# Positions spread by a multiplication, softplus series on GpSimd, 1 - a^2 by a square, and identity multiplications in the norms' idle stretches

## The chip, the cores and the metric

One core of one Trainium2 chip. The metric is the device time of one execution in microseconds (us); it is the median of three runs where several are told of. The profile is of one execution.

## The reference, cut to what matters

Two layers over 256 tokens of width 1024. Each layer is a token mixer (retention with rotary angles, causal pooling, a gated linear recurrence), a layer norm, a mixture of 64 experts with top-8 routing and a shared expert, and a second layer norm. The change touches the rotary angles, the recurrence's decay, and what TensorE does around the norms.

```python
def rope_tables(positions):
    half = RET_DH // 2
    inv = ROPE_BASE ** (-jnp.arange(half, dtype=jnp.float32) / half)
    ang = positions.astype(jnp.float32)[:, None] * inv[None, :]
    return jnp.cos(ang), jnp.sin(ang)
...
    log_a = RG_C * r * jax.nn.log_sigmoid(lam.astype(f32))
    a = jnp.exp(log_a)
    b = jnp.sqrt(-jnp.expm1(2.0 * log_a)) * (i * conv)
    _, h = lax.associative_scan(_lin_comb, (a, b), axis=1)
...
        x = layer_norm(ALPHA * x + m, ln1_g[l], ln1_b[l])
        f = moe_ffn(x.reshape(B * S, D), router_w[l], ...)
        x = layer_norm(ALPHA * x + f, ln2_g[l], ln2_b[l])
```

## The kernel before, in words

Each engine has a program of its own, written out by hand, and the engines meet at semaphores. Nothing plans the order: an engine's order is the order of the lines in its block (sync, L321; tensor, L457; scalar, L811; gpsimd, L1009; vector, L1086). All four compute engines walk the same loop over the two layers.

**Weight pieces.** The mixer's weights come in 72 pieces of 128x1024 per layer, in a ring of four. SP loads a piece into `raw` (`piece`, L327), ACT rounds it to `whi` (`hi_part`, L816), and GpSimd (even pieces) or DVE (odd pieces) forms the rest `wlo = raw - whi` (`lo_part`, L313; its line is L318). TensorE (PE) multiplies in three products, lo by hi, hi by lo and hi by hi (`split3`, L459, lines L461 to L463): 24 multiplications of 256 columns for a piece of a projection. SP loads a piece only once the wlo of the piece four before it is done, and ACT rounds one only once PE has used the piece four before it.

**Start of a layer.** PE turns x by 16 transposes (`turn_x`, L511; line L519), ACT rounds the result (`xs_hi`), DVE forms the rest (`xs_lo`, L1188), and then the projections run: pieces 0 to 11 for pooling and recurrence, 12 to 19 for queries and keys, then values, gates and the rest. Ahead of the first layer DVE runs a prologue (L1107 to L1150): it waits for lambda, for the positions (both by ACT's DMA queue, the positions copied to all 128 partitions, lambda read element by element) and forms the angles with their range reduction, then the softplus of lambda by a series of 16 steps (`log_step`, L1116, L1139 to L1148), each of which waits for the one before. The series handles 128x8 elements, both layers at once. SP's small loads, those of `rows` and others (L348 to L361), stand between weight pieces 3 and 4.

**GpSimd in the projections** (L1017 to L1049): the even wlo parts, and between them the pooling sums of 13 single steps, each waited for (`step`, L1024): L1032 behind piece 8, L1034 to L1036 behind piece 10, L1038 to L1041 behind piece 12, then pieces 14, 16, 18 and 20.

**DVE in the projections** (L1193 to L1238): odd wlo parts, copies out of the accumulators (L1196, L1221), the convolution in 16 taps (`conv_tap`, L1207; L1211 and L1214) and the rotary products (L1233 to L1238).

**The recurrence's root.** ACT forms a = exp(-x) (L869) and u = tanh(x) (L872) of x = 8 r softplus; DVE forms 1/(1 + u) by an addition (L1271) and a reciprocal of 128x1024 (L1273), and multiplies by u (L1274); ACT takes the root of twice that (L896). Behind the reciprocal in DVE's order stand the pooling branch's rest (L1278), a gate (L1281) and `decay(2)`, `decay(3)` (L1254), the masks of the last two heads' scores, for which PE waits at L569.

**The norms.** Norm 1 goes tile by tile (`tile_norm`, L1155); PE turns each tile once it is done (`turn_x(l, xt2_ps, (7, 12))`, L641) and then runs the router (L648). Norm 2 (`norm`, L1167) follows the last expert's additions (`add`, L744; L1532 on DVE), and PE's next work is the turn of x in the next layer.

Of the kernel before, what the change touches and what calls it, by code (L numbers as in the profile page):

```python
# [22 lines left out]
F32 = mybir.dt.float32  # L23
R32 = mybir.dt.float32r
I32 = mybir.dt.int32
ALU = mybir.AluOpType
# [24 lines left out]
SOFTPLUS_STEPS = 16  # L51
# [71 lines left out]
def trunk(nc, x, positions, tables, w_in, gate_b, w_branch, w_out, pool_w, pool_scale, rg_conv_w, rg_conv_b,  # L123
          rg_wa, rg_ba, rg_wx, rg_bx, rg_lambda, ln1_g, ln1_b, router_w, router_bias, exp_w1, exp_w3, exp_w2,
          sh_w1, sh_w3, sh_w2, ln2_g, ln2_b, out):
    with ExitStack() as ctx:
# [48 lines left out]
        pos_i = at("pos_i", [S], I32, r1 + 6 * UNIT)  # L175
        ang = at("ang", [S], F32, r1 + 6 * UNIT + S * 4)
# [22 lines left out]
        recip_u = at("recip_u", [H, S], F32, place[0] - 2 * UNIT)  # L199
# [61 lines left out]

        pos_in, first_in, x_in, tab_in = plain("pos_in"), plain("first_in"), [plain("x_in0"), plain("x_in1")], plain("tab_in")
        rows_ps, start_dve = sig("rows_ps", 1), plain("start_dve")
        rope, rope_act, lam_in, softplus, softplus_act = plain("rope"), sig("rope_act", 2), plain("lam_in"), plain("softplus"), plain("softplus_act")
        raw_in = [sig(f"raw_in{i}", 16 * N_PIECES // RING) for i in range(RING)]
        hi_done = sig("hi_done", N_PIECES)
        lo_even, lo_odd = sig("lo_even", N_PIECES // 2, 1), sig("lo_odd", N_PIECES // 2, 1)
        used = sig("used", N_PIECES, RING)
# [7 lines left out]
        ri_ps, r_done, i_done, a_done, u_done = sig("ri_ps", 2), sig("r_done", 4), sig("i_done", 4), sig("a_done", 4), sig("u_done", 4)  # L276
        lru, lru_root = sig("lru", 10), sig("lru_root", 1)
# [34 lines left out]

        def lo_part(eng, vec, l, a, n=0, i=0):  # L313
# [8 lines left out]
        def _(sp):  # L322
# [17 lines left out]
            with sp.Fori(0, DEPTH) as l:  # L340
# [6 lines left out]
                sp.wait_ge(start_dve, 3)  # L347
# [110 lines left out]
        def _(pe):  # L458
# [52 lines left out]
            def turn_x(l, done, normed):  # L511

                for t in range(T):
# [3 lines left out]
                    for kk in range(4):  # L517
# [3 lines left out]
                        if t == T - 1:  # L521
                            mm.then_inc(done.sem, 1)

# [5 lines left out]
            pe.reg_mov(fours, 0)  # L529
            with pe.Fori(0, DEPTH) as l:  # L530
                turn_x(l, xt_ps, (-2, 0))
                pe.wait_ge(xs_lo_done.sem, xs_lo_done(l, 2))
                wide(l, 0, 0, second=lambda: pe.wait_ge(xs_lo_done.sem, xs_lo_done(l, 4)))
# [107 lines left out]
                turn_x(l, xt2_ps, (7, 12))  # L641
# [162 lines left out]
                for i in range(1, 4):  # L804
                    pe.wait_ge(y_lo_done, 16 * b_last + 13 + i)
                    mm = add(i)
                    if i > 1:
                        mm.then_inc(added[i - 2], 1)


        @block.scalar  # L811
        def _(act):
# [11 lines left out]
            act.dma_start(pos_i[:], positions.unsqueeze(0).to_broadcast([P, S])).then_inc(pos_in, 16)  # L824
# [735 lines left out]
```

## Time and profile before

| | |
|---|---|
| median of three runs | 1509.08 us (1508.49 to 1509.78) |
| the profiled execution's own time | 1511.47 us |
| its span, first to last instruction | 1509.7 us |
| busy share of the span: PE, DVE, ACT, POOL | 96%, 42%, 28%, 18% |
| mean granted TensorE clock | 0.985 |

In the rows below PE is TensorE's multiplications and PEld its weight loads, DVE is VectorE, ACT ScalarE, POOL GpSimd and SP the engine that asks for most transfers. L12 is line 12 of the kernel before. Times count from the first instruction. An arrow in square brackets names what ended the idle time ahead of an instruction.

### The profile page before, as it was taken

The page shows a single profiled execution, that of the slowest core. Times are in us where ns is not written, and L with a number is a line of the kernel's source. Part 1 is how long each engine was busy: PE and PEld are TensorE (multiplying, and loading weights), DVE is VectorE, ACT ScalarE, POOL GpSimd, SP SyncE. Part 2 cuts the span into 40 slices and gives each one's busy share as a digit, 9 for nine tenths or more (in the row PEclk, how much of TensorE's full clock was granted, in tenths as well). Part 3 has the DMA queues.
Part 4 walks back from the last instruction along what each step waited for, and adds up shares of the span by engine and source line. Part 5 has one row for each costly group of instructions (what it writes and reads, how often), then busy time and mean ns, then how long its engine had stood idle before and what let it go on. Part 6 is the DMA issues. An engine that isn't in the chain of part 4 may idle for free.

```text
span 1509.7 us, 22501 instructions
## 1 busy us (share of the span) xinstructions
PE 1450.8 (96%) x8538; PEld 940.8 (62%) x8538; DVE 631.4 (42%) x938; ACT 428.4 (28%) x612; POOL 264.9 (18%) x173
## 2 busy tenths in 40 slices
PE   5999999999999999999989999989999999999996
PEld 5998997554454455445479899965455445445543
DVE  5886645332223223222369775462223222322324
ACT  3465543021112112111243655521112111211211
POOL 2662442100000000000046434410000000000000
PEclk9999999999999999999989999999999999999998
DMA  7656675689999999999676567648999999999993
GB/s 243 228 170 209 217 258 223 265 353 420 420 421 421 421 421 421 421 420 419 244 229 203 179 198 240 220 195 334 399 420 419 421 421 421 421 421 420 421 419 124
DMA packets 132659, 495.93 MB, mean 329 GB/s; under 512 B 7160, under 2 KB 76136, under 8 KB 82920
## 3 DMA queue, kind: packets, MB, share of 16 engines
q1 hardware_dynamic: 131256, 494.03, 83.4%
q8 instruction: 44, 0.72, 0.2%
q0 software_dynamic: 144, 0.79, 0.1%
q10 hardware_dynamic: 1184, 0.14, 0.1%
q14 instruction: 31, 0.25, 0.1%
HBM read 493.88 MB, written 1.05 MB: 328 GB/s over the span
## 4 chain that ended last, share of the span: by engine, by line
PE 90%; DVE 5%; issue 2%; ACT 1%; DMA 0%; DVEq 0%; ACTq 0%
PE bank L715 29%; PE bank L725 15%; PE bank L697 8%; PE bank L749 8%; PE bank L461 8%; PE bank L462 8%; PE bank L463 8%; PE bank L654 1%; PE bank L681 1%; PE bank L735 1%; DVE recip_u L1273 1%; PE bank L740 1%; PE bank L648 1%; ACT whi L814 1%; DMA lam<-in_rg_lambda_dram 0%
## 5 line engine op out<-in xcount | busy, mean ns | idle before, releaser
L715 PE MATMUL bank<-weights,xg 128*64 128x512 f32 x2048 | 445.0, 592 | 0.0
L715 PEld LDWEIGHTS bank<-weights,xg 128*64 128x64 f32 x2048 | 146.9, 137 | 291.5 <-issue 291.2
L461 PE MATMUL bank<-xs_hi,wlo 128*128 128x256 f32 x768 | 220.1, 287 | 15.2 <-DVE xs_lo L1188 13.0
L318 POOL TENSOR_TENSOR wlo<-raw,whi 128x1024 fp32r<-128x1024 f32 x72 | 179.3, 2491 | 277.8 <-ACT whi L814 277.2
L725 PE MATMUL bank<-weights,m_ht 128*64 128x512 f32 x1024 | 227.2, 595 | 0.7 <-ACT m_ht L968 0.7
L462 PE MATMUL bank<-xs_lo,whi 128*128 128x256 f32 x768 | 216.2, 282 | 0.0
L463 PE MATMUL bank<-xs_hi,whi 128*128 128x256 f32 x768 | 216.1, 281 | 0.0
L814 ACT ACTIVATE whi<-raw 128x1024 fp32r<-128x1024 f32 x144 | 150.6, 1059 | 166.4 <-PE bank L463 125.9
L1080 POOL TENSOR_TENSOR pick_w<-pick,weight 128x256 f32<-128x256 f32 x64 | 37.9, 613 | 854.6 <-PE bank L740 838.0
L1489 DVE TENSOR_TENSOR m_t<-bank,m_sg 128x256 f32<-128x256 f32 x64 | 27.2, 425 | 354.3 <-ACT m_sg L964 354.3
L1484 DVE SCALAR_TENSOR_TENSOR y_lo<-bank,slot_gate,y_hi 128x512 fp32r<-128x512 f32 x128 | 96.1, 751 | 166.6 <-ACT y_hi L972 166.6
L461 PEld LDWEIGHTS bank<-xs_hi,wlo 128*128 128x128 f32 x768 | 146.1, 190 | 18.5 <-issue 13.9
L318 DVE TENSOR_TENSOR wlo<-raw,whi 128x1024 fp32r<-128x1024 f32 x72 | 114.4, 1590 | 98.1 <-ACT whi L814 97.9
L725 PEld LDWEIGHTS bank<-weights,m_ht 128*64 128x64 f32 x1024 | 71.1, 137 | 132.0 <-issue 127.5
L462 PEld LDWEIGHTS bank<-xs_lo,whi 128*128 128x128 f32 x768 | 146.0, 190 | 1.5 <-issue 1.5
L463 PEld LDWEIGHTS bank<-xs_hi,whi 128*128 128x128 f32 x768 | 145.8, 190 | 0.0
L964 ACT ACTIVATE m_sg<-bank 128x256 f32<-128x256 f32 x64 | 24.6, 385 | 405.6 <-PE bank L715 405.6
L972 ACT ACTIVATE y_hi<-bank,slot_gate 128x512 fp32r<-128x512 f32 x128 | 88.0, 687 | 144.1 <-PE bank L725 144.1
L697 PE MATMUL bank<-pick,xs_lo 128*128 128x256 f32 x512 | 126.9, 287 | 0.0
L697 PE MATMUL bank<-pick,xs_hi 128*128 128x256 f32 x512 | 123.9, 281 | 0.0
L1475 DVE COPY xg<-bank 128x512 f32<-128x512 f32 x64 | 44.3, 692 | 153.3 <-PE bank L697 153.3
L749 PE MATMUL bank<-y_lo,pick_t 128*128 128x512 f32 x256 | 103.6, 405 | 0.0
(231 smaller groups left out, 1707.5 us busy)
## 6 DMA issues: line engine op xcount, KB each, us to landing
weights<-in_exp_w_dram SPq DMA_DIRECT2D x192, 2048.0 KB, 17.8
raw<-in_w_in_dram SPq DMA_DIRECT2D x104, 512.0 KB, 4.7
raw<-in_w_branch_dram SPq DMA_DIRECT2D x24, 512.0 KB, 4.0
raw<-in_w_out_dram SPq DMA_DIRECT2D x16, 512.0 KB, 3.7
shw<-in_sh_w_dram SPq DMA_DIRECT2D x6, 1024.0 KB, 5.0
lnp<-in_ln_g_dram SPq DMA_DIRECT2D x4, 512.0 KB, 6.4
lnp<-in_ln_b_dram SPq DMA_DIRECT2D x4, 512.0 KB, 7.9
x_tok<-in_x_dram SPq DMA_DIRECT2D x2, 512.0 KB, 5.6
```

The lines of the kernel that those rows point to most:

```text
L318: vec.tensor_tensor(wlo[:, s], raw[:, s], whi[:, s].bitcast(F32), ALU.subtract).then_inc(which.sem, 1)
L461: nc.tensor.matmul(o, a_lo, b_hi, start=start, stop=False, skip_group_check=True)
L462: nc.tensor.matmul(o, a_hi, b_lo, start=False, stop=False, skip_group_check=True)
L463: return nc.tensor.matmul(o, a_hi, b_hi, start=False, stop=stop, skip_group_check=True)
L697: mm = nc.tensor.matmul(o, lhs, pick[:, t].rearrange("p e c -> p (e c)"), start=t == 0 and part == 0, stop=t == 1 and part == 1)
L715: mm = nc.tensor.matmul(bank[UP_BANK[X]][64 * e:64 * e + 64, :], xg[:, k, (2 * X + e) * CAP:(2 * X + e + 1) * CAP], slots[n % SLOTS][:, :, ...
L725: mm = nc.tensor.matmul(bank[Y_BANK[i]][64 * e:64 * e + 64, :], m_ht[:, X, j, 64 * e:64 * e + 64], slots[n % SLOTS][:, X, e, j * D + half ...
L749: mm = nc.tensor.matmul(bank[2 * t + half][:, :], pick_t[:, X, t * P:(t + 1) * P], y[:, i], start=False, stop=False, skip_group_check=True)
L814: return nc.scalar.activation(o, i, ACT.Copy)
L972: nc.scalar.activation(y_hi[:, i], bank[Y_BANK[i]][:, :], ACT.Copy, scale=slot_gate[:, i // 2:i // 2 + 1]).then_inc(y_hi_done, 1)
L1475: v_.tensor_copy(xg[:, 2 * g:2 * g + 2].rearrange("p k s -> p (k s)"), bank[GATHER_BANK[g]][:, :]).then_inc(xg_dve, 1)
L1484: v_.scalar_tensor_tensor(y_lo[:, i], bank[Y_BANK[i]][:, :], slot_gate[:, i // 2:i // 2 + 1], y_hi[:, i].bitcast(F32), ALU.mult, ALU.subtr ...
```

## The change

- The positions are loaded as one row, turned to floats by DVE on one partition, and copied to all partitions by a multiplication with a row of ones. Lambda is loaded as eight rows and transposed by PE.
- The prologue keeps the first steps of the softplus (exponential, and the quotient z); the series in z^2 moves to GpSimd (`log_series`), in 20 single steps that are done anew in each layer, 8 behind the wlo of piece 10 and 12 behind that of piece 12. DVE's two scalings by 8 (`SP8`, `NSP8`) move from the second chunk to behind the last conv taps, where DVE now waits for the series.
- 1 - a^2 is formed as tanh(x) (1 + a^2): ACT squares a, DVE adds 1 and multiplies; the addition of u, the reciprocal and the factor 2 of the root go.
- The wlo of piece 0 is split in two halves, DVE's (`lo_first`, first thing in a layer) and GpSimd's.
- TensorE multiplies a tile by itself (`warm`, 128 columns, results unused): zeros ahead of the first layer; the identity between the two tiles of both turns of x (6 and 15 times), behind the turn at a layer's start (6) and behind the experts' last addition (31).
- GpSimd's load of the tables waits for weight piece 0 instead of the second half of x.

```diff
-SOFTPLUS_STEPS = 16
+WARM_FIRST, WARM_BETWEEN, WARM_TURNED, WARM_SUM = 15, 6, 6, 31
...
+        def lo_first(eng, vec, l, half):
+
+            eng.wait_ge(hi_done.sem, hi_done(l, 1))
+            k = slice(half * PB // 2, (half + 1) * PB // 2)
+            vec.tensor_tensor(wlo[:, 0, k], raw[:, 0, k], whi[:, 0, k].bitcast(F32), ALU.subtract).then_inc(((first_half, lo_even)[half]).sem, 1)
...
                 sp.dma_start(rw[:], router_w[l].rearrange("(q k) e -> q k e", k=KD)).then_inc(rw_in.sem, 16)
+                wait_alone(sp, first_half, l, 1)
                 for a in range(RING, P_QK):
...
+            def warm(n, tile, to=2):
+
+                for _ in range(n):
+                    nc.tensor.matmul(bank[to][:, 0:P], tile, tile, start=True, stop=True)
+
+            def turn_x(l, done, normed, between):
...
+                    if t == 0:
+                        warm(between, ident, 0)
...
+            pe.wait_ge(start_dve, 1)
+            warm(2, merged[:, 0, 0:P])
+            pe.wait_ge(pos_float, 1)
+            nc.tensor.matmul(bank[1][:, 0:S], one_row[0:1, :], pos_f[0:1, :], start=True, stop=True).then_inc(pos_ps, 1)
+            warm(3, merged[:, 0, 0:P])
+            pe.wait_ge(first_in, 16)
+            pe.wait_ge(lam_in, 16)
+            nc.tensor.transpose(bank[3][:, 0:DEPTH * H], lam_rows[0:DEPTH * H, :], ident[0:DEPTH * H, 0:DEPTH * H]).then_inc(lam_ps, 1)
             with pe.Fori(0, DEPTH) as l:
-                turn_x(l, xt_ps, (-2, 0))
+                turn_x(l, xt_ps, (-2, 0), WARM_BETWEEN)
+                warm(WARM_TURNED, ident)
                 pe.wait_ge(xs_lo_done.sem, xs_lo_done(l, 2))
+                pe.wait_ge(first_half.sem, first_half(l, 1))
...
-                turn_x(l, xt2_ps, (7, 12))
+                turn_x(l, xt2_ps, (7, 12), WARM_FIRST)
...
+                warm(WARM_SUM, ident, 4)
...
-            act.dma_start(pos_i[:], positions.unsqueeze(0).to_broadcast([P, S])).then_inc(pos_in, 16)
...
+            act.dma_start(pos_i[0:1, :], positions.unsqueeze(0)).then_inc(pos_in, 16)
+            act.dma_start(lam_rows[0:DEPTH * H, :], rg_lambda.rearrange("l (n c) -> (l n) c", c=P)).then_inc(lam_in, 16)
...
+                nc.scalar.activation(one_a2[:], ag[:], ACT.Square).then_inc(a2_done.sem, 1)
                 hi_part(l, P_G)
...
-                nc.scalar.activation(rg[:], rg[:], ACT.Sqrt, scale=2.0).then_inc(lru_root.sem, 1)
+                nc.scalar.activation(rg[:], rg[:], ACT.Sqrt).then_inc(lru_root.sem, 1)
...
+            def log_series(l, half):
...
+                if half == 0:
+                    pool.wait_ge(lam_part, 3)
+                    step(g.tensor_tensor(sq, z, z, ALU.mult))
+                    step(g.tensor_scalar(acc, sq, 1.0 / 17, None, ALU.mult))
+                for c in ((15, 13, 11), (9, 7, 5, 3))[half]:
+                    step(g.tensor_scalar(acc, acc, 1.0 / c, None, ALU.add))
+                    step(g.tensor_tensor(acc, acc, sq, ALU.mult))
+                if half == 1:
+                    step(g.tensor_scalar(acc, acc, 1.0, 2.0, ALU.add, ALU.mult))
+                    step(g.tensor_tensor(acc, acc, z, ALU.mult))
+                    step(g.tensor_scalar(sq, whole_lam, -1.0, 0.0, ALU.mult, ALU.max))
+                    g.tensor_tensor(sq, acc, sq, ALU.add).then_inc(softplus.sem, 1)
...
-            pool.wait_ge(x_in[1], 16)
+            pool.wait_ge(raw_in[0].sem, 16)
...
-                lo_part(pool, g, l, 0)
+                lo_first(pool, g, l, 1)
...
                 lo_part(pool, g, l, 10)
+                log_series(l, 0)
...
                 lo_part(pool, g, l, 12)
+                log_series(l, 1)
...
+                v_.tensor_copy(pos_f[0:1, :], pos_i[0:1, :]).then_inc(pos_float, 1)
+                dve.wait_ge(pos_ps, 1)
                 dve.wait_ge(first_in, 16)
-                step(v_.tensor_scalar(ang[:], ang[:], tb("freq"), None, ALU.mult))
+                step(v_.tensor_scalar(ang[:], bank[1][:, 0:S], tb("freq"), None, ALU.mult))
...
-                for c in (15, 13, 11, 9, 7, 5, 3):
-                    log_step(v_.scalar_tensor_tensor(lam_t[:, 3], lam_t[:, 3], 1.0 / c, lam_t[:, 2], ALU.add, ALU.mult))
...
             with dve.Fori(0, DEPTH) as l:
+                lo_first(dve, v_, l, 0)
...
+                dve.wait_ge(softplus.sem, softplus(l, 20))
+                v_.tensor_scalar(parl[:, SP8:SP8 + H], lam_t[:, 2, bass.ds(l * H, H)], RG_C, None, ALU.mult).then_inc(par_ready.sem, 1)
...
-                chain(v_.tensor_scalar(recip_u[:], rg[:], 1.0, None, ALU.add))
                 lo(l, P_G + 3)
-                chain(v_.reciprocal(recip_u[:], recip_u[:]))
-                chain(v_.scalar_tensor_tensor(rg[:], rg[:], 1e-34, recip_u[:], ALU.max, ALU.mult))
+                dve.wait_ge(a2_done.sem, a2_done(l, 1))
+                chain(v_.tensor_scalar(one_a2[:], one_a2[:], 1.0, None, ALU.add))
+                chain(v_.scalar_tensor_tensor(rg[:], rg[:], 1e-34, one_a2[:], ALU.max, ALU.mult))
```

## Rows read from the trace of the kernel before

**Rows 1.** The page: the span, and busy time with share and instructions by engine.

```profile
span 1509.7 us, 22501 instructions
PE 1450.8 (96%) x8538; PEld 940.8 (62%) x8538; DVE 631.4 (42%) x938; ACT 428.4 (28%) x612; POOL 264.9 (18%) x173
```

**Rows 2.** Waits of PE: line, who was waited for, us in total, times, longest.

```profile
PE bank L519 <- DVE x_tok L1181: 8.0, 2, 7.4
PE bank L569 <- DVE decayed L1254: 5.5, 2, 2.8
```

**Rows 3.** Timeline of the start: start, us, engine, line, operation [idle before <- releaser].

```profile
6.24 3.69 PE L519 MATMUL bank<-tab,x_tok 128*128 128x128 f32 x16 [6.24 <-DMA x_tok<-in_x_dram]
8.61 0.17 DVE L1123 SCALAR_TENSOR_TENSOR lam_t<-lam 128x8 f32<-128x8 f32 x1 [7.16 <-DMA lam<-in_rg_lambda_dram]
15.46 2.34 POOL L318 TENSOR_TENSOR wlo<-raw,whi 128x1024 fp32r<-128x1024 f32 x1 [1.49 <-ACT whi L814]
15.52 2.31 DVE L1142 TENSOR_TENSOR lam_t<-lam_t 128x8 f32<-128x8 f32 x1
20.16 2.48 DVE L1188 TENSOR_TENSOR xs_lo<-bank,xs_hi 128x512 fp32r<-128x512 f32 x4
21.68 0.58 PE L461 MATMUL bank<-xs_hi,wlo 128*128 128x256 f32 x1 [11.75 <-DVE xs_lo L1188]
```

**Rows 4.** Stretches: busy time (x instructions) by engine, PEclk, DMA share, GB/s.

```profile
core 0: us, PE busy (x) PEld busy (x) DVE busy (x) ACT busy (x) POOL busy (x), PEclk, DMA share, GB/s
4.00:21.30 17.30, 3.69 (x16) 3.14 (x16) 11.74 (x29) 7.53 (x11) 5.40 (x3) 1.00 1.08 344
21.70:24.40 2.70, 2.70 (x12) 2.70 (x13) 2.70 (x4) 0.00 (x0) 0.00 (x0) 1.00 0.00 0
117.00:120.10 3.10, 3.10 (x8) 1.51 (x6) 0.97 (x2) 2.60 (x3) 0.00 (x0) 0.50 0.64 233
250.90:256.70 5.80, 5.80 (x18) 3.70 (x19) 1.38 (x2) 2.48 (x3) 0.00 (x0) 0.50 1.02 428
769.00:778.00 9.00, 9.00 (x79) 9.00 (x78) 3.11 (x3) 2.13 (x2) 2.80 (x2) 1.00 1.10 340
```

**Rows 5.** Chain that ended last, two of its pieces: start, us, what.

```profile
104.17 6.55 DVE recip_u L1273
129.09 0.86 PE bank L609 x2
```

**Rows 6.** Timeline of PE at norm 1, and of ACT behind norm 2.

```profile
250.87 1.97 PE L519 MATMUL bank<-tab,x_tok 128*128 128x128 f32 x8 [3.68 <-DVE x_tok L1165]
774.83 1.07 ACT L814 ACTIVATE whi<-raw 128x1024 fp32r<-128x1024 f32 x1 [7.00 <-DMA raw<-in_w_in_dram]
```

**Rows 7.** Timeline of POOL, DVE and PE in the projections, layer 0, then layer 1.

```profile
46.98 1.46 POOL L1035 TENSOR_TENSOR pool_b<-pooled 128x762 f32<-128x762 f32 x1 [0.18 <-POOL pooled L1034]
48.60 0.96 POOL L1036 COPY pool_b<-pooled 128x6 f32<-128x6 f32 x1 [0.17 <-POOL pool_b L1035]
54.00 0.72 POOL L1040 TENSOR_TENSOR pool_b<-pooled 128x248 f32<-128x248 f32 x1 [0.18 <-POOL pooled L1039]
54.13 4.20 DVE L1214 SCALAR_TENSOR_TENSOR conv<-mix,parl,conv 128x255 f32<-128x255 f32 x4
54.89 0.19 POOL L1041 COPY pool_b<-pooled 128x8 f32<-128x8 f32 x1 [0.17 <-POOL pool_b L1040]
55.64 2.41 POOL L318 TENSOR_TENSOR wlo<-raw,whi 128x1024 fp32r<-128x1024 f32 x1 [0.56 <-ACT whi L814]
66.56 0.38 PE L461 MATMUL bank<-xs_hi,wlo 128*128 128x256 f32 x1 [0.94 <-DVE wlo L318]
797.88 2.40 POOL L318 TENSOR_TENSOR wlo<-raw,whi 128x1024 fp32r<-128x1024 f32 x1 [3.20 <-ACT whi L814]
804.43 4.96 POOL L318 TENSOR_TENSOR wlo<-raw,whi 128x1024 fp32r<-128x1024 f32 x2 [0.56 <-POOL pool_b L1041]
811.26 0.39 PE L461 MATMUL bank<-xs_hi,wlo 128*128 128x256 f32 x1 [1.21 <-DVE wlo L318]
```

More of the change, by code:

```diff
@@ L175, in trunk @@
         pos_i = at("pos_i", [S], I32, r1 + 6 * UNIT)
+        pos_f = at("pos_f", [S], F32, r1 + 6 * UNIT + 3 * S * 4)
+        lam_rows = at("lam_rows", [P], F32, r1 + 7 * UNIT)
+        one_row = at("one_row", [P], F32, r1 + 7 * UNIT + P * 4)
         ang = at("ang", [S], F32, r1 + 6 * UNIT + S * 4)
@@ L198, in trunk @@
         merged = keep("merged", [4, 2 * S])
-        recip_u = at("recip_u", [H, S], F32, place[0] - 2 * UNIT)
+        one_a2 = at("one_a2", [H, S], F32, place[0] - 2 * UNIT)
         br_hi = keep("br_hi", [2, KB, S], R32)
@@ L260, in sig @@
             return Signal(nc, ctx, name, n, credit)
+        lam_neg, lam_part, pos_float, pos_ps, lam_ps, lam_sb = plain("lam_neg"), plain("lam_part"), plain("pos_float"), plain("pos_ps"), plain("lam_ps"), plain("lam_sb")
         pos_in, first_in, x_in, tab_in = plain("pos_in"), plain("first_in"), [plain("x_in0"), plain("x_in1")], plain("tab_in")
         rows_ps, start_dve = sig("rows_ps", 1), plain("start_dve")
-        rope, rope_act, lam_in, softplus, softplus_act = plain("rope"), sig("rope_act", 2), plain("lam_in"), plain("softplus"), plain("softplus_act")
+        rope, rope_act, lam_in, softplus, softplus_act = plain("rope"), sig("rope_act", 2), plain("lam_in"), sig("softplus", 20), plain("softplus_act")
         raw_in = [sig(f"raw_in{i}", 16 * N_PIECES // RING) for i in range(RING)]
@@ L823, in _ @@
             act.sem_inc(table_loaded.sem, table_loaded.credit)
-            act.dma_start(pos_i[:], positions.unsqueeze(0).to_broadcast([P, S])).then_inc(pos_in, 16)
-            with nc.allow_non_contiguous_dma(reason="one value per partition"):
-                act.dma_start(lam[:], rg_lambda.rearrange("l (n c) -> c l n", c=P)).then_inc(lam_in, 16)
-            act.wait_ge(softplus, 1)
+            act.dma_start(pos_i[0:1, :], positions.unsqueeze(0)).then_inc(pos_in, 16)
+            act.dma_start(lam_rows[0:DEPTH * H, :], rg_lambda.rearrange("l (n c) -> (l n) c", c=P)).then_inc(lam_in, 16)
+            act.wait_ge(lam_neg, 1)
             nc.scalar.activation(lam_t[:, 1], lam_t[:, 0], ACT.Exp).then_inc(softplus_act, 1)
@@ L842, in _ @@
                     if a == 8:
-                        act.wait_ge(rope, 11)
+                        act.wait_ge(rope, 10)
                         for part in range(2):
@@ L1011, in _, with step @@
             g = nc.gpsimd
+            def log_series(l, half):
+                done = [8 * half]
+                def step(ins):
+                    done[0] += 1
+                    ins.then_inc(softplus.sem, 1)
+                    wait_alone(pool, softplus, l, done[0])
+                whole_lam = lam[:].rearrange("p l h -> p (l h)")
+                z, sq, acc = (lam_t[:, i] for i in (1, 2, 3))
+                if half == 0:
[10 more added lines that the diff above has]
+                    g.tensor_tensor(sq, acc, sq, ALU.add).then_inc(softplus.sem, 1)
             pool.sem_inc(lo_even.sem, lo_even.credit)
-            pool.wait_ge(x_in[1], 16)
+            pool.wait_ge(raw_in[0].sem, 16)
             pool.dma_start(tab[:, TAB_FIRST:], tables[:, TAB_FIRST:TAB_KEPT]).then_inc(tab_in, 16)
@@ L1102, in _ @@
                 dve.sem_inc(free.sem, free.credit)
+            v_.memset(one_row[0:1, :], 1.0)
+            v_.memset(merged[:, 0, 0:P], 0.0).then_inc(start_dve, 1)
+            v_.memset(rows[:], 0.0).then_inc(start_dve, 1)
             v_.memset(eps[:, 0:1], LN_EPS).then_inc(start_dve, 1)
             v_.memset(eps[:, 1:2], GN_EPS).then_inc(start_dve, 1)
-            v_.memset(rows[:], 0.0).then_inc(start_dve, 1)
             def prologue():
-                turn, log = [0], [0]
+                turn = [0]
                 def step(ins):
```

52 lines of the change are left out of this document (23 added, 29 removed).

## The prediction, made before the changed kernel was built or run

> **What bounds the kernel now.** I read the page first: TensorE (PE) is busy for 96% of a span of 1509.7 us [rows 1], so only a stage in which PE waits, or in which its clock is low, can give time back. Then PE's own waits [rows 2]: the largest are the first multiplication, the second norm (7.4 us) and the masked scores (5.5 us in two waits, one in each layer); norm 1 follows in a later group. Then the timeline of each stretch.
>
> *Start* [rows 3]. PE turns x from 6.24 on (16 transposes, 3.69 us) and then stands still for 11.75 us until 21.68. What ends last is DVE: its prologue (rope angles, then the softplus series of lambda) began only at 8.61, when lambda had landed, and DVE gets to the xs_lo parts at 20.16. From L1142 on, the series alone takes 15.52 to 20.16. L1142, which handles 8 columns, took 2.31 us, because GpSimd's wlo of 2.34 us ran from 15.46 to 17.80: the two engines wait for each other.
>
> *Clock* [rows 4]. At 2.4 GHz PE issued 79 projection multiplications in 9.0 us (0.114 each); right after the start 12 in 2.7 us (0.225, the 1.2 GHz level; the clock column has no change on record there). The granted clock was 0.50 after the scores' wait (117.0 to 120.1) and behind norm 1 (250.9 to 256.7), each time after PE had been idle.
>
> *Scores.* In each layer DVE spends 6.55 us on one reciprocal [rows 5] ahead of the last two masks, and PE waits up to 2.8 us for them [rows 2].
>
> **The change, part by part.** The sum is against the profiled execution, 1511.47 us, 2.4 above the median of 1509.08 (0.16%); I take the saving off the median.
>
> *Start.* DVE loses the series (4.6 us up to 20.16), but keeps three steps of it; it gains a copy of lambda and half of wlo piece 0. The positions come as one row and lambda as eight rows, so DVE should begin well before 8.61: no later than x itself, 6.24, in my reading. If nothing but the series went, xs_lo would begin at 15.5 + 0.7 (half a wlo) and the first multiplication at 17.5 (two xs_lo parts of 0.62 each [rows 3]). PE itself needs 6.24, half of 3.69, six warm-up multiplications and two transposes. A 128-column multiplication in this format costs 0.215 us, a quarter of the 512-column one of 0.86 [rows 5]; at 1.2 GHz 0.43. So the first turned part is there between 8.7 and 11.2, and the first multiplication, after an ACT copy and two xs_lo parts (1.9 together), between 10.6 and 13. DVE 2.4 us earlier, and waiting about 1 us less for GpSimd, whose wlo is halved, makes 14.1 of the 17.5, and that is late, since the small transfers are asked for ahead of x. I take 12.8: 8.9 us saved. The warm-ups before it save half of the 2.7 us at the low clock, 1.35. **Sum -10.2**, bounds -5.5 (17.5 stays) and -12. Weight piece 4 sets no limit: the DMA engines were full from 4.0 to 21.3 [rows 4]; even if it lands only then, it is ready at 24.8 (1.07 on ACT, 2.4 on GpSimd), and PE asks for it at 12.8 + 4 times 2.8, 24.0, so 0.8 at most. Queues: SP gets one wait ahead of the fifth load; what it waits for, DVE's half, is done before the first xs_lo part, so nothing. POOL's table load waits for weight piece 0 instead of x; behind it stands a wlo that needs that piece anyway: nothing.
>
> *Reciprocal.* Gone are 6.55 us of DVE; in its place ACT does one Square of 128x1024, which I price as the copy of that shape, 1.07 us [rows 6], behind Tanh and ahead of two weight parts. DVE then reaches the masks about 5.5 us earlier, more than the 2.8 us by which they were late, so the wait goes, and with it the low-clock stretch of 3.1 us, of which half is 1.55. What is late next is PE itself. -2.8 - 1.4 per layer, **-8.4**; bounds -6 (the Square delays the piece that PE needs) and -9.
>
> *Norm 1.* 15 multiplications (3.2 us) lie in the wait of 3.68 us ahead of L519 [rows 6]; they cost nothing as long as DVE's normalization takes that long. 250.9 to 256.7 then runs at 2.4 GHz; half of 5.8 us is 2.9, less what waits for copies: -2.75 per layer, **-5.5**; bounds 0 and -6.
>
> *Norm 2.* 31 multiplications (6.7 us) lie in the wait of 7.4 us [rows 2]. The faster start of layer 1 gains almost nothing: ACT waited 7.0 us for weight piece 4 until 774.83 [rows 6], and with ACT's 1.07 and GpSimd's 2.4 it is ready at 778.3. PE was dense until 778 [rows 4] and came to it just then; faster, it would only wait there. **-0.1.** After the last layer the 31 run beside DVE's norm: nothing.
>
> *The series on GpSimd.* This is the part that costs. 20 single steps per layer, each waited for, now stand between its wlo parts: 8 behind piece 10, 12 behind piece 12. GpSimd's copies of 8 columns took 0.19, the pause behind a step 0.17 [rows 7]. For a two-input operation of 8 columns the nearest row is 0.72 at 248 columns (L1040); with 1.46 at 762 (L1035) it leaves 0.36 for no columns, with the wlo's 2.41 at 1024 it leaves 0.18. I take 0.35 for ten two-input steps, as L1035 is the plainer of the two, and 0.25 for ten one-input ones, between the copies and that: 0.30, with the pause 0.475, 9.5 us. Three DVE wlo parts get in between (L1036: 0.96 instead of 0.19, 0.77 each): 2 more. In layer 0 the wlo of piece 14 ended at 58.05. PE was free for piece 15 at 65.6 (66.56 less its wait of 0.94), so it began piece 14, of 24 multiplications or 2.8 us, at 62.8. It is late by 11.5 - 4.8 = 6.7, and the old wait of 0.94 is inside that: +5.8. In layer 1 GpSimd idled 3.20 us before 797.88, and its piece 14 ended at about 806.9, the first of two that took 4.96 from 804.43; that becomes 806.9 + 11.5 - 3.2 = 815.2, and piece 15 starts 2.8 later, at 818.0 instead of 811.26: +6.7. Together +12.5. After such a wait PE runs at 1.2 GHz; by rows 4 that loses 1.5 to 2.9, I take 2 per layer: +4. **Sum +16.5.** Bounds: all steps like the copies, nothing in between and no low clock, +4; all like the 248-column row, +33. Behind the late wlo stand GpSimd's later pieces, and on DVE the rope work, which now waits for the series; both end before the late piece 14 does.
>
> Total: -10.2 - 8.4 - 5.5 - 0.1 + 16.5 = -7.7, so **1501.4 us**.
>
> **The rivals.** *The series is cheap:* its steps cost 0.365 with the pause, it mostly fits into the 4.8 us that GpSimd is ahead, and PE's wait stays too short for the clock to fall: +4 instead of +16.5, 1489 us. For: the copies of 0.19. Against: two inputs cost more in every other row.
>
> *Each series step waits for a DVE conv tap* (slower): the taps (L1214) run in the same stretch, and if GpSimd and DVE take strict turns, each of the 16 taps of a layer holds a step up by a tap, 0.45 us (4.20 us for four, less the wlo of 2.4 among them), 7.2 per layer, +14.4 together: 1515.8 us. The gain of 7.7 is used up when about half of the taps do so. For: L1142, and L1036's 0.96. Against: L1041 took its plain 0.19 while L1214 ran from 54.13 to 58.33 [rows 7], so a tap appears to fit into the pause. The Trainium skill (SBUF — State Buffer, section "SBUF: two separate sides") says that the port pair of DVE and GpSimd is an exclusive lock for the whole instruction and that the loser fully blocks. By that rule the rival's time holds; the trace agrees at L1142 and doesn't at L1041.
>
> *The warm-ups don't keep the clock:* identity or zero multiplications leave it at 1.2 GHz; 5.5 and 1.35 are lost: 1508.3. For: 16 transposes from 6.24 did not raise it by 21.7. Against: it is TensorE work of the kind that holds it elsewhere.
>
> *DVE's prologue stays late:* the positions land no sooner than lambda did, or the way over PE and back costs what the small transfers save. Then the first multiplication comes at 17.5, the start gives 5.5 instead of 10.2, and the time is 1506.1. For: every step of the prologue waits for the one before. Against: lambda's 4-byte elements, for which DVE waited until 8.61 [rows 3], are now eight rows, and 4.6 us of series are gone in any case.
>
> **How the numbers follow.** A change under about 0.2%, 3 us, can't be told from none here. Forecast 0.56 (its own range 1494 to 1508), cheap series 0.17, turns with the taps 0.12, warm-ups without effect 0.08, late prologue 0.07. Faster means under 1506.1: 0.50 + 0.17 + 0.02 + 0.03 = 0.72. Same, 1506.1 to 1512.1: 0.05 + 0.03 + 0.05 + 0.04 = 0.17. Slower, the rest: 0.11. The range of 1490 to 1510 leaves out most of the turns and half of the cheap series, about 0.2.
>
> **What would show it.** Right: PE's first projection near 13 and at 0.114 from the start; no wait at the masks and no reciprocal; granted clock 1.0 behind norm 1; PE's largest new wait, 6 to 8 us, for GpSimd's wlo of piece 14 in each layer, with a low clock after it; the fifth weight piece still landing at its old distance from the second norm. Wrong: a series step under 0.37 or over 0.65 us from start to start, no wait for piece 14, a low clock right after the warm-ups, or a first projection later than 16.

## The result, and the profile after

The changed kernel takes 1506.7 us in the median of 20 runs (1502.67 to 1511.45), the kernel before 1509.82 in as many (1508.49 to 1514.36): a ratio of 0.9975, with a 95% interval of 0.9966 to 0.9984. It is faster, by 3 us, where 7.7 were forecast. Its profiled execution took 1509.21 us, 2.3 under that of before. Between its own runs lie almost 9 us, three times the difference in question, so the medians decide and the trace explains.

The page's first lines (span; busy time, share and instructions by engine), against [rows 1]. TensorE (PE) is busier, since its identity multiplications count as work:

```profile
span 1507.4 us, 23111 instructions
PE 1479.1 (98%) x8783; PEld 972.5 (65%) x8783; DVE 609.6 (40%) x929; ACT 429.6 (29%) x614; POOL 273.0 (18%) x213
```

PE's waits (line, who was waited for, us in total, times, longest), against [rows 2]. The masked scores (`decayed`) and the first wait of 11.75 us are gone, and the second norm's wait has shrunk from 7.4 to 1.9; in their place stands GpSimd's (POOL's) wlo:

```profile
PE bank L473 <- POOL wlo L329: 13.4, 3, 5.8
PE bank L698 <- DVE chosen L1490: 2.9, 2, 1.5
PE bank L536 <- DVE x_tok L1232: 1.9, 1, 1.9
```

The timeline of the start, against [rows 3]: start, us, engine, line, operation, [idle before <- releaser]. Lambda is there at 6.01 instead of 8.61, the first projection comes at 12.04 instead of 21.68, and then PE stands still at its fifth weight piece:

```profile
6.01 0.17 DVE L1194 SCALAR_TENSOR_TENSOR lam_t<-lam 128x8 f32<-128x8 f32 x1
10.43 2.48 DVE L1245 TENSOR_TENSOR xs_lo<-bank,xs_hi 128x512 fp32r<-128x512 f32 x4
12.04 0.38 PE L473 MATMUL bank<-xs_hi,wlo 128*128 128x256 f32 x1 [0.28 <-DVE xs_lo L1245]
...
14.63 4.04 SPq L344 DMA_DIRECT2D raw<-in_w_in_dram  x4
...
22.42 1.06 ACT L845 ACTIVATE whi<-raw 128x1024 fp32r<-128x1024 f32 x1 [7.72 <-DMA raw<-in_w_in_dram]
...
25.96 0.58 PE L473 MATMUL bank<-xs_hi,wlo 128*128 128x256 f32 x1 [2.16 <-POOL wlo L329]
```

The timeline of POOL and PE in the projections, against [rows 7]. A step of the series takes 0.20 with two inputs, 0.23 with one, and a pause of 0.18 to 0.20; four steps (two per layer) take 0.98 to 1.32, all of them beside a wlo part on DVE; the one shown here falls on DVE's wlo of 40.15 to 41.38. Then come the two long waits of PE, one in each layer:

```profile
40.15 1.32 POOL L1058 TENSOR_SCALAR lam_t<-lam_t 128x8 f32<-128x8 f32 x1 [0.28 <-POOL lam_t L1057]
41.66 0.41 POOL L1060 TENSOR_SCALAR lam_t<-lam_t 128x8 f32<-128x8 f32 x1 [0.19 <-POOL lam_t L1058]
42.25 0.20 POOL L1061 TENSOR_TENSOR lam_t<-lam_t 128x8 f32<-128x8 f32 x1 [0.18 <-POOL lam_t L1060]
42.65 0.23 POOL L1060 TENSOR_SCALAR lam_t<-lam_t 128x8 f32<-128x8 f32 x1 [0.20 <-POOL lam_t L1061]
...
54.65 0.20 POOL L1066 TENSOR_TENSOR lam_t<-lam_t 128x8 f32<-128x8 f32 x1 [0.18 <-POOL lam_t L1065]
...
58.93 5.11 POOL L329 TENSOR_TENSOR wlo<-raw,whi 128x1024 fp32r<-128x1024 f32 x2 [0.58 <-POOL pool_b L1099]
...
61.33 0.58 PE L473 MATMUL bank<-xs_hi,wlo 128*128 128x256 f32 x1 [5.48 <-POOL wlo L329]
...
808.56 0.58 PE L473 MATMUL bank<-xs_hi,wlo 128*128 128x256 f32 x1 [5.80 <-POOL wlo L329]
```

Stretches, against [rows 4]: length, busy time (x instructions) by engine, granted clock of PE, DMA share, GB/s. From above: behind the fifth piece (clock 0.51), behind piece 14 (0.51), behind the masks (1.00, was 0.50), behind norm 1 (1.00, was 0.50), and, new, behind the wait for the chosen experts (0.50):

```profile
26.10:29.30 3.20, 3.20 (x16) 3.20 (x17) 2.98 (x4) 1.43 (x2) 2.68 (x1) 0.51 0.46 139
61.50:66.90 5.40, 5.40 (x26) 5.40 (x27) 3.63 (x2) 0.05 (x1) 2.54 (x1) 0.51 0.79 253
113.00:118.00 5.00, 5.00 (x30) 3.76 (x29) 3.17 (x4) 4.18 (x6) 0.79 (x1) 1.00 0.98 324
247.00:252.00 5.00, 4.79 (x26) 3.09 (x25) 1.29 (x2) 2.81 (x5) 0.00 (x0) 1.00 1.01 423
264.75:268.15 3.40, 3.40 (x10) 2.79 (x10) 2.89 (x13) 0.00 (x0) 0.00 (x0) 0.50 0.00 0
```

In the trace of before, PE waits for the chosen experts for 1.47 us too, and the clock stays up behind it:

```profile
270.60:274.00 3.40, 3.38 (x20) 3.12 (x21) 3.07 (x15) 0.00 (x0) 0.00 (x0) 1.00 0.00 0
```

**Where the time went.** The same multiplication of PE stands in both traces, so the lead of the changed kernel can be read at chosen ones; each difference of two leads is what the stretch between them won (-) or lost (+), in us:

| up to | before | after | lead | this stretch | predicted |
|---|---|---|---|---|---|
| first projection, and the low clock behind it | 24.40 | 13.56 | -10.85 | -10.85 | -10.2 |
| fifth weight piece, and the low clock behind it | 36.13 | 29.11 | -7.0 | +3.85 | 0 |
| first multiplication of piece 15 | 66.56 | 66.61 | +0.05 | +7.05 | +7.8 |
| behind the masks | 120.54 | 116.12 | -4.4 | -4.45 | -4.2 |
| behind norm 1 | 256.24 | 249.63 | -6.6 | -2.2 | -2.75 |
| behind the chosen experts | 273.35 | 268.17 | -5.2 | +1.4 | 0 |
| layer 1, behind norm 2 and its low clock | 768.57 | 764.28 | -4.3 | +0.9 | -0.1 |
| layer 1, piece 15 | 811.26 | 813.85 | +2.6 | +6.9 | +8.7 |
| layer 1, behind the masks | 863.63 | 861.96 | -1.7 | -4.3 | -4.2 |
| layer 1, behind norm 1 | 1000.65 | 996.76 | -3.9 | -2.2 | -2.75 |
| layer 1, behind the chosen experts | 1017.60 | 1014.95 | -2.65 | +1.25 | 0 |
| the end | 1509.7 | 1507.4 | -2.3 | +0.35 | 0 |

The largest predicted items are all there. What eats the forecast are three smaller ones: the fifth weight piece, the fall of the clock behind the chosen experts, and the second norm. But one trace can't say whether these belong to the kernel, and in front of piece 14 a loss may cost nothing, because PE waits there anyway. So the parts were taken out one by one.

### The profile page after: what moved, and what is told of

It reads as the page before. It is cut to its first block, busy times and chain, and to the rows that moved or that the text cites. A ratio compares the mean times of both kernels' runs of the same rounds, so it can differ in the third digit from the quotient of the medians.

```text
span 1507.4 us, 23111 instructions
## 1 busy us (share of the span) xinstructions
PE 1479.1 (98%) x8783; PEld 972.5 (65%) x8783; DVE 609.6 (40%) x929; ACT 429.6 (29%) x614; POOL 273.0 (18%) x213
## 4 chain that ended last, share of the span: by engine, by line
PE 91%; issue 4%; POOL 3%; DVE 2%; POOLq 0%; ACT 0%; DVEq 0%
PE bank L745 29%; PE bank L755 15%; PE bank L727 8%; PE bank L779 8%; PE bank L473 8%; PE bank L474 8%; PE bank L475 8%; PE bank L684 1%; POOL wlo L329 1%; PE bank L711 1%; PE bank L765 1%; PE bank L770 1%; PE bank L678 0%; PE bank L580 0%; POOL lam_t L1060 0%
## 5 line engine op out<-in xcount | busy, mean ns | idle before, releaser
L329 POOL TENSOR_TENSOR wlo<-raw,whi 128x1024 fp32r<-128x1024 f32 x70 | 174.0, 2487 | 210.6 <-ACT whi L845 209.3
L473 PEld LDWEIGHTS bank<-xs_hi,wlo 128*128 128x128 f32 x768 | 147.8, 192 | 16.5 <-POOL wlo L329 14.1
```

The costliest lines, as they stand in the source:

```text
L329: vec.tensor_tensor(wlo[:, s], raw[:, s], whi[:, s].bitcast(F32), ALU.subtract).then_inc(which.sem, 1)
L473: nc.tensor.matmul(o, a_lo, b_hi, start=start, stop=False, skip_group_check=True)
```

## The experiments

Each time is compared with the kernel before, timed on the same chip in the same rounds; as not all kernels ran on one chip, kernels are compared with each other by their ratios too. Medians are in us, ratios with their 95% interval.

**The changed kernel once more** (nothing edited).

> The changed kernel once more, nothing edited. If the shares read from its first trace are properties of the kernel, PE's two long waits for GpSimd's wlo of piece 14 come back at 5.8 and 6.1 us, the start at about 12.2, and the clock falls again behind the wait of 1.8 us for the chosen experts, in both layers; ratio to before 0.9975. If that fall behind the chosen experts is an accident of one run, it is missing in at least one layer here, with 1.4 us less per layer.

1506.16 (1503.63 to 1509.67, 12 runs), ratio 0.9967 (0.9955 to 0.9978). The waits for piece 14, the one at the fifth piece and the fall behind the chosen experts in both layers come back. The fall behind the fifth piece does not: the wait is much the same (2.02 us), and the clock stays up. The stretch behind it, to be read against the first of the changed kernel's above (29 multiplications in 3.2 us instead of 16):

```profile
26.10:29.30 3.20, 3.20 (x29) 3.20 (x29) 2.97 (x4) 1.31 (x2) 2.70 (x1) 1.00 0.50 159
```

That saves 1.4 us until 29, of which some 0.7 are left at piece 15. So the waits belong to the kernel; where the clock falls is partly a matter of the run.

The times of single runs go with this. Of the changed kernel's first 20 runs the five with a mean granted clock of 0.994 took 1502.67 to 1504.28, the five with 0.990 or 0.991 took 1508.56 to 1511.45.

**The reciprocal back in the changed kernel.**

> The changed kernel with the reciprocal of before in place of the Square. Theory (the Square's gain is real and nothing behind gives it back): PE's wait for the masked scores of 2.6 to 2.8 us and the low clock behind it come back in each layer, 4.3 us each, so 8.6 us more than the changed kernel, about 1515. Rival (the gain at the masks is partly given back later): under 5 us more, below 1512.

```diff
-                nc.scalar.activation(one_a2[:], ag[:], ACT.Square).then_inc(a2_done.sem, 1)
...
+                chain(v_.tensor_scalar(one_a2[:], rg[:], 1.0, None, ALU.add))
                 lo(l, P_G + 3)
-                dve.wait_ge(a2_done.sem, a2_done(l, 1))
-                chain(v_.tensor_scalar(one_a2[:], one_a2[:], 1.0, None, ALU.add))
+                chain(v_.reciprocal(one_a2[:], one_a2[:]))
```

1514.99, ratio 1.0026 (1.0015 to 1.0036): 8.8 us more than the same kernel with the Square. The wait of before is back, in PE's timeline of this run:

```profile
115.57 0.70 PE L599 MATMUL bank<-decayed,val 128*128 128x256 f32 x2 [2.70 <-DVE decayed L1310]
```

**The kernel before with nothing but the Square.**

> The kernel before with nothing but the Square in place of the reciprocal. Theory (the Square's gain is independent of the rest): 8.8 us less than before, the difference measured between the changed kernel with and without it, so a ratio of 0.994, about 1502; everything else in the change, the faster start included, then costs 4 us in sum. Rival (part of the Square's gain needs the other parts): less than 6 us, a ratio over 0.996.

1503.13, ratio 0.9952 (0.9938 to 0.9967), 6.9 us less than the kernel before on the same chip. By the ratio that is 7.2, with an interval of 5.0 to 9.4 that holds the theory's 8.8 and leaves the rival little room. The Square by itself beats the whole change: the rest of it together costs 2 to 4 us.

**The series later on GpSimd**: 8 steps behind the wlo of piece 16, 12 behind that of piece 20; the scalings behind DVE's rope work.

> The series' 20 steps stay on GpSimd but stand behind the wlo parts of pieces 16 and 20, and the two scalings that read the result stand behind the rope work on DVE. Theory (the steps ahead of piece 14 are what eats the gain): PE's two waits for piece 14 of 5.8 and 6.1 us fall to at most 1.2 each and the low clock behind them (2.4 and 1.8 us) goes, so 12 to 14 us less than the changed kernel, about 1493. Rival (the pieces behind the start are paced by something else, the landing of weights or ScalarE, and the series only takes its place): the waits come back at other pieces of the same stretch, and the time is within 4 us of the changed kernel, 1503 or more.

```diff
                 lo_part(pool, g, l, 10)
-                log_series(l, 0)
...
+                lo_part(pool, g, l, P_QK + 2)
+                lo_part(pool, g, l, P_QK + 4)
+                log_series(l, 0)
+                lo_part(pool, g, l, P_QK + 6)
+                lo_part(pool, g, l, P_QK + 8)
+                log_series(l, 1)
```

1497.83, ratio 0.9905 (0.9887 to 0.9922): 8.3 us less, between the two expectations. The long waits for piece 14 are gone, but 1.5 us of waiting came back at piece 15, whose wlo on DVE stands behind eight conv taps (L1270), and smaller ones at three later pieces of each layer. PE's waits (the 2.5 is that at the fifth piece), then DVE's timeline ahead of piece 15:

```profile
PE bank L473 <- POOL wlo L329: 4.3, 5, 2.5
PE bank L473 <- DVE wlo L329: 3.8, 4, 1.6
```

```profile
51.89 7.52 DVE L1270 SCALAR_TENSOR_TENSOR conv<-mix,parl,conv 128x254 f32<-128x254 f32 x8
59.33 1.21 DVE L329 TENSOR_TENSOR wlo<-raw,whi 128x1024 fp32r<-128x1024 f32 x1
```

**The series on DVE**, as 12 fused steps behind its rope work, none on GpSimd.

> The changed kernel with the series as 12 fused steps on DVE behind its rope work, where DVE stood idle for 3.2 us in the kernel with the late series, and no step of it on GpSimd. Theory (what is left of the series' cost in the late version are GpSimd's 20 steps, which hold up DVE's and GpSimd's weight parts): the waits of 0.6 to 0.9 us at later pieces shrink and the time is 2 to 3 us under the late version's 1497.8, about 1495. Rival (the convolution taps on DVE ahead of piece 15 set the end of this stretch): the same time as the late version within 1 us, and PE's wait of 1.5 us at piece 15 stays.

```diff
+                series(v_.tensor_tensor(sq, z_, z_, ALU.mult))
+                series(v_.tensor_scalar(acc, sq, 1.0 / 17, None, ALU.mult))
+                for c in (15, 13, 11, 9, 7, 5, 3):
+                    series(v_.scalar_tensor_tensor(acc, acc, 1.0 / c, sq, ALU.add, ALU.mult))
```

1493.31 (1490.56 to 1494.32), ratio 0.9883 (0.9864 to 0.9902): 16.7 us less than before, 13 less than the changed kernel. Against the late version it is 4.5 less by the medians and 3.3 by the ratios; their intervals overlap, but all four runs lie below every run of the late version. That fits the theory, by which GpSimd's steps cost what the late version still lost: the small waits at later pieces are gone from the trace. On DVE seven of them take 1.37 us together, where GpSimd needs 14 steps:

```profile
78.75 1.37 DVE L1293 SCALAR_TENSOR_TENSOR lam_t<-lam_t 128x8 f32<-128x8 f32 x7
```

The wait at piece 15 stays, 2.3 us at its longest, so in that the rival was right.

**Norm 1 without its 15 identity multiplications.**

> The changed kernel without the 15 identity multiplications in the first norm of each layer. Theory (they only move the fall of the clock from the norm to the wait for the chosen experts): the clock is low behind the norm again, 2.2 us lost per layer, and full behind the chosen experts, 1.4 us won per layer, so 1.6 us more in all, about 1508. Rival (what stood in the prediction, 2.75 us per layer): 5.5 us more, about 1512.

The edit is `WARM_FIRST = 0`. 1508.47, ratio 0.9980 (0.9971 to 0.9990), 2.3 us more than the changed kernel beside it: nearer to the theory's 1.6 than to 5.5. In layer 0 the clock does what the theory says. Behind norm 1 it is down, behind the chosen experts up, with the same wait of 1.45 us in front of it:

```profile
245.90:249.30 3.40, 3.40 (x10) 1.79 (x10) 0.96 (x2) 2.43 (x3) 0.00 (x0) 0.51 1.01 422
249.30:262.00 12.70, 12.70 (x60) 10.31 (x58) 6.54 (x28) 4.91 (x4) 5.67 (x2) 1.00 0.42 175
263.40:268.00 4.60, 4.33 (x25) 3.98 (x26) 4.02 (x17) 0.00 (x0) 0.05 (x1) 1.00 0.00 0
```

Here the low stretch lasts 3.4 us and not the 5.8 of [rows 4]. PE's idle time ahead of it is 3.69 in this trace and 3.68 in that of before [rows 6]; the length of a fall isn't fixed by the wait either.

In layer 1 of the same trace the clock is down behind both, so the theory holds there by half. The stretches behind norm 1 and behind the chosen experts:

```profile
989.90:993.30 3.40, 3.23 (x11) 2.33 (x12) 1.50 (x3) 1.80 (x3) 0.00 (x0) 0.51 1.01 422
1010.40:1013.80 3.40, 3.40 (x10) 2.68 (x9) 2.17 (x9) 0.00 (x0) 1.19 (x2) 0.50 0.00 0
```

The traces of all the kernels here, before and after included, say how far the theory carries. PE waits 1.44 to 1.48 us for the chosen experts in each of their layers. Where the clock was up behind norm 1, it falls at this wait in 10 of 18 layers; where it was down behind norm 1, in 1 of 14. In the changed kernel it falls in all four layers of two traces, in the version with the series on DVE in none of two, in that called "all together" below neither.

**No identity multiplications in the loop at all**: in the changed kernel, and in three versions without the long wait for piece 14: with the late series, with the series on DVE, and in the version called "all together" below.

> The changed kernel with none of the identity multiplications in the loop (15, 6, 6 and 31 set to 0; the five zero multiplications ahead of the loop stay). Theory (the first norm is worth 2.3 us as measured, the rest next to nothing, since what the start loses is lost in front of piece 14 anyway and the second norm gives back on the way to the loop's head what it wins at the clock): 1 to 3 us more than the changed kernel's 1506.2 to 1506.7, about 1508. Rival (the prediction's 1.35 and 2 times 2.75, with the second norm as cover): 6.9 us more, about 1513.

1506.99 (1506.33 to 1508.42), ratio 0.9978 (0.9969 to 0.9987), against 0.9975 and 0.9967 with them: by the ratios 0.5 and 1.7 us more, by the medians 0.3 and 0.8. The mean granted clock of these runs is 0.982 to 0.984, against 0.990 to 0.994 with them, but not all of that costs time, as part of the low clock lies where PE waits. Stretches of this trace around norm 2 and behind it; the clock is down for 17.1 us, of which PE is busy for 9.35:

```profile
740.00:747.50 7.50, 5.20 (x22) 2.66 (x20) 4.63 (x8) 1.97 (x2) 0.00 (x0) 1.00 0.52 160
747.50:764.60 17.10, 9.35 (x41) 8.55 (x42) 14.85 (x18) 7.62 (x11) 3.66 (x2) 0.50 0.47 136
764.60:780.00 15.40, 15.40 (x132) 15.40 (x131) 6.19 (x6) 8.00 (x9) 7.44 (x4) 1.00 0.87 278
```

Yet it reaches piece 14 of layer 1 no later than the changed kernel does: GpSimd sets that time.

> The kernel with the late series and none of the identity multiplications in the loop (15 and 6 and 6 and 31 set to 0; the five zero multiplications ahead of it stay). Theory (they only move low clock from one place to another, apart from the start): 1 us lost at the start, 0.8 us per layer in the first norm, none at the second: 2 to 3 us more than the late series alone. Rival (the sum of the prediction, 1.35 at the start and 2.75 per layer): 6.9 us more.

> The kernel with the series on DVE behind the rope work, and none of the identity multiplications in the loop (the five zero multiplications ahead of it stay). With the series off GpSimd nothing long stands in front of piece 14 that could swallow what the start gains or loses. Theory (the identity multiplications only move the fall of the clock to another place): within 2.5 us of the 1493.3 with them. Rival (they are worth what the prediction gave them, and the wait for piece 14 hid it in the changed kernel): 6 to 7 us more, 1499 to 1500.

> The kernel with the series on DVE, the earlier pieces 4 to 7 and piece 15 ahead of the last taps, without the identity multiplications in the loop. In its one trace with them the clock fell nowhere before the last norm, and its four runs lie between 1488.1 and 1497.9. Theory (identity multiplications only move the fall): the median stays within 2.5 us of 1494.8. Rival (with no long wait left they hold the clock up throughout): it rises by 4 us or more, to 1499.

1498.69, 1494.49 and 1496.59, ratios 0.9916, 0.9889 and 0.9902, against 0.9905, 0.9883 and 0.9904 with them. By these ratios they bring 1.7, 0.9 and 0 us. The rivals of 6.9, 6 to 7 and 4 us fall, and with them the thought that the wait for piece 14 only hid their gain. With the series on DVE the two traces, with and without, show where much of it goes. The identity multiplications win 2.3 and 1.5 us in the two norms 1 and keep that behind the chosen experts, and they win 2.9 us behind norm 2. But they lose 1.5 us ahead of the turn of x in layer 1 and 1.1 between there and piece 15, and at the masks of layer 0 the version without them is 2.4 us ahead: with them PE waits 1.55 us at the fifth piece, and the clock falls behind piece 15. That leaves 2.2 us between these two traces.

**20 instead of 31 at the end of a layer**, with the late series.

> The kernel with the late series, and 20 instead of 31 identity multiplications at the end of each layer. Theory (PE's way back to the head of the loop, 2 us, can't start before the multiplications end and now lies behind DVE's norm): PE's wait for the first turned half of layer 1 ends with DVE's last step on it, 1.3 us earlier relative to the last sum, and the time falls by about 1 us. Rival (the identity multiplications are what keeps the clock, and fewer of them let it fall): the low clock behind the norm lasts longer and the time is the same or up to 2 us more.

1495.7 (1494.92 to 1498.4), ratio 0.9898 (0.9883 to 0.9913), which overlaps the late version's 0.9905: undecided in time. The step that was expected did not come. DVE's last step on the first half ends at 750.18, and PE still begins only at 751.43 (a multiplication of this format leaves two records, so 20 are 40, of which the first ten lie ahead of the window):

```profile
743.76 3.51 PE L526 MATMUL bank<-tab 128*128 128x128 f32 x30
751.43 1.94 PE L536 MATMUL bank<-tab,x_tok 128*128 128x128 f32 x8 [4.15 <-DVE x_tok L1234]
```

The trace's record of PE's queue tells why. The branch to the head of the loop starts 1.8 us ahead of the last identity multiplication, at 745.22, and takes 5.9 us, to 751.08. With 31 of them it starts later and takes 3.6 us in the second run of the changed kernel and 4.1 in the late version. Without any it takes as long as here, 5.7 us in the kernel before and 5.4 to 6.1 in the others, but starts so much earlier that PE is at the head of the loop 2.5 to 3.2 us ahead of DVE's last step on the first half. So the way back was mis-sized (2 us in the expectation, since only its end had been seen), and 20 are still too many. The row names DVE's L1234 as releaser, which started at 750.11; it wasn't that.

**Weight pieces 4 to 7 asked for earlier**, ahead of `inv_n`, `small_w` and the router's weights: in the changed kernel, and with the late series.

> The changed kernel, series where it is, with weight pieces 4 to 7 asked for earlier as above. Theory (the series sets when piece 14 is ready, and PE would only stand there longer): PE's wait at piece 4 goes, its wait at piece 14 in layer 0 grows from 5.8 to 6.4 us to 8 or more, and the time is within 1.5 us of the changed kernel. Rival (the late piece 4 also delays GpSimd, so the whole chain moves up): 2.5 to 3.5 us less.

> The kernel with the late series, and SP asks for weight pieces 4 to 7 ahead of the table of 512 KB, the three small matrices and the router's weights instead of behind them, in both layers. Theory (at the start PE stands still because the fifth weight piece lands behind those 1.5 MB): PE's wait of about 2.5 us at piece 4, 14 us behind the first projection, and the low clock behind it go, and most of that comes through to the end: 2 to 3.5 us less than the late series alone (1497.8), about 1495. Rival (DVE's convolution ahead of piece 15 is the next limit and takes it up): within 1 us of it.

```diff
+                wait_alone(sp, first_half, l, 1)
+                for a in range(RING, 2 * RING):
+                    piece(l, in_piece(l, XP0 + (a // 2) * CW, a % 2), a)
                 sp.dma_start(inv_n[:].rearrange("p h s -> p (h s)"), tables[:, TAB_KEPT:TAB_W]).then_inc(inv_in.sem, 16)
```

In the changed kernel: 1506.95, ratio 0.9970 (0.9960 to 0.9980), no difference. The stretches show it. The wait at the fifth piece is gone (PE busy for all of 20 to 30, clock 1.00), and what it saves is spent, not at piece 14 alone as expected, but at piece 12 (45 to 52, where 2.8 us are idle) and piece 14 (54 to 62, with 5.3):

```profile
20.00:30.00 10.00, 10.00 (x87) 10.00 (x86) 3.84 (x5) 2.44 (x4) 2.55 (x2) 1.00 1.06 324
45.00:52.00 7.00, 4.21 (x36) 4.00 (x35) 5.48 (x9) 1.06 (x1) 5.37 (x10) 1.00 0.18 54
54.00:62.00 8.00, 2.73 (x18) 2.52 (x17) 7.59 (x8) 1.40 (x2) 6.91 (x7) 0.78 0.02 5
```

With the late series: 1496.3, ratio 0.9909 (0.9893 to 0.9925), not to be told from 0.9905.

**All together**: series on DVE, earlier pieces, and DVE's wlo of piece 15 ahead of the last four conv taps.

> The kernel with the series on DVE behind the rope work, weight pieces 4 to 7 asked for ahead of the table and small matrices, and DVE's part of weight piece 15 ahead of the last four convolution taps instead of behind them. Theory (piece 4's landing and the taps ahead of piece 15 are the two next limits): no wait over 1 us at pieces 4, 14 and 15, and 4 to 6 us less than the kernel with the series on DVE alone, 1489 to 1491. Rival (each gain is lost again at the next weight piece): within 2 us of it.

1494.77 from four runs between 1488.1 and 1497.89, ratio 0.9904 (0.9885 to 0.9922): no better than the series on DVE alone. Its profiled execution is the fastest of all (1488.1); in it the clock is up until the last norm, and the waits for weight pieces are short, in all of the kernel:

```profile
PE bank L475 <- DVE wlo L329: 1.1, 2, 0.5
PE bank L475 <- POOL wlo L329: 0.9, 2, 0.4
```

The other three runs took 6 to 10 us more, at a mean granted clock of 0.995 to 0.997 where the profiled one had 1.000. These shares of 1490 us are 4.5 to 7.5 us, an estimate of what the falls cost if PE was busy through them; behind which waits the clock fell, no trace shows. That stays open. Every version with the series behind piece 14 is faster than both kernels; the lowest median is that of the series on DVE.

## Why the prediction was wrong, by its own steps

By the runs, the parts come to this, in us:

| part | predicted | measured |
|---|---|---|
| reciprocal | -8.4 | -8.8 in the changed kernel, -7 alone |
| start, without identity multiplications | -8.85 | -8.6 to -9.5 (series on DVE without them, against the Square alone: medians, ratios; the series on DVE is taken to cost nothing) |
| identity multiplications (1.35 at the start, norm 1 5.5, norm 2 0.1) | -6.95 | 0 to -1.7 |
| series on GpSimd | +16.5 | +13 (changed kernel against series on DVE) |
| sum | -7.7 | -3.1 and -4.6 (two sets of runs) |

The parts were measured in different kernels, so they don't add up to the sum exactly.

- **Start**: right in mechanism, place and size (12.8 forecast, 12.04 measured). Its step on weight piece 4 was wrong. The prediction took 21.3 as the latest landing, from the end of the full stretch of DMA before; the landing that ScalarE waited for came at 22.4, PE stood for 2.16 us and, in one of two traces, lost 1.4 more to the clock. It cost the kernel nothing in the end, as the run with the earlier pieces shows: the series takes it all.
- **Reciprocal**: right in wait and clock.
- **Norm 1, the step that failed.** The prediction let the clock stay up "behind norm 1", and it does, 1.00 where it was 0.50; so the rival that the warm-ups don't keep the clock is wrong in its mechanism. What failed is the silent step after it, that a clock which is kept once stays kept, and with it the term of -5.5. PE's next wait, 1.5 us for the chosen experts, was in the trace of before too, without a fall behind it. In the changed kernel, with the fall at norm 1 taken away, it comes there. Of the 2.75 per layer 2.2 were won and 1.25 to 1.4 given back 15 us later, and the runs, with 2.3 us for both layers instead of 5.5, agree. Why the clock falls at this wait in some kernels and runs and not in others stays open.
- **Norm 2**: the -0.1 came out at +0.9 in the trace above and at -0.5 in the second one of the changed kernel, and its reason was wrong. Weight piece 4 did not hold PE there; ScalarE began on it 13.6 us behind PE's turn of x, where it was 15.2 in the kernel before. The 31 multiplications, costed at nothing because they lie in the wait, push PE's branch to the head of the loop out of that same wait, so that PE turns x 1.45 us behind DVE's last step on the first half (755.88 against 754.43), where it was 0.06 in the kernel before. A low clock right after the warm-ups, one of the prediction's signs of being wrong, shows here in the first trace (756.37 to 759.78, clock 0.52) and not in the second.
- **Series**: right in mechanism, 3.5 us too dear. PE's waits for piece 14 were 5.5 and 5.8 us, a little under the 6 to 8 that were named. A step cost 0.40 where nothing interfered, against 0.475 forecast, and the 20 of layer 0 took 10.1 us in two groups, against 11.5 with the wlo parts that get between.
- **Turns with the taps**: they did not decide. The 20 steps of layer 0 took 2.3 us more than 20 of their shortest, where strict turns would have held them up by 7.2. By the rule of the Trainium skill (SBUF — State Buffer, "SBUF: two separate sides"), the loser of the shared ports is fully blocked for the other's instruction. Single steps show such a stop (1.32 for one of 0.23), the sum of 16 taps doesn't. The long stops don't come from the taps: in the ten traces with the steps on GpSimd every step of more than 0.6 us ran beside a wlo part on DVE, and the 130 steps beside nothing but taps took 0.20 to 0.55.

The direction was right and the size was not, and most of the error lies in one term, that of the identity multiplications; the series, too dear by 3.5, made up for half of it, which is luck. Two rivals came nearer in time, the late prologue (1506.1) and the warm-ups without effect (1508.3), but neither in mechanism: the first projection came at 12.04 and not at 17.5, and the clock behind norm 1 was up. In time alone the identity multiplications did come close to the second of these rivals, as what they win in one place they lose in another.

## What to carry to other kernels

Price a clock that is kept up by filler work over the whole stretch up to the next wait, not only over the stretch that was slow: the fall may just come at a later short wait, and filler at the end of a loop also delays the branch. Where one engine's part sets a later time by itself (here GpSimd's wlo of piece 14), gains ahead of it are not added but swallowed, so find the last such point first, and move the work that makes it late. A chain of tiny dependent steps belongs on the engine that can fuse two operations into one step, in a gap of that engine, and not ahead of the part that another engine waits for.

## What the runs showed of the hardware that was not expected

- The same wait of PE (1.45 us idle, chosen experts) is followed by a fall of the clock in one kernel and not in another, even in one layer and not in the other of one run, and the same wait at the fifth piece in one run of a kernel and not in the next. Runs of one kernel that lie 7 to 10 us apart go with this: the traces at hand differ in how many falls they hold, from none ahead of the last norm to six.
- PE's branch back to the head of this loop takes 3.4 to 6.1 us in the records of 16 traces, 5.7 in the kernel before, where it ends 3.0 us ahead of PE's turn of x and costs nothing. On GpSimd a two-input step of 8 columns (0.20) is no dearer than a one-input one (0.23).
